# Normalising the attention maps of the odd layer on ScalarE instead of VectorE

## The diff under test

In every attention, and not in the even one alone, ScalarE normalises the maps of a round, behind the copies of the transposed maps of the round before. VectorE signals the reciprocals and goes on; only the maps of kind 2, which the even attention alone has, are still multiplied by VectorE. As the condition on the phase is dropped, the two moba attentions (4 maps each) change in the same way as the odd one (16 maps).

```diff
@@ act_attention
                     act.eng.wait_ge(pt_ready, m["t"] + 1)
-                for m in ms[2 * k:2 * k + 2] if phase == "even" else ():
+                for m in ms[2 * k:2 * k + 2]:
                     act_normalise(act, m)
@@ dve_attention
-                    if phase == "even":
-                        dve.tell(nc.vector.reciprocal(st[:, 6:8], st[:, 2:4]), s["token_scale"])
-                        if m["diff"] != 2:
-                            continue
-                        dve.eng.wait_ge(probs_done, m["g"])
-                    else:
-                        dve.do(nc.vector.reciprocal(st[:, 6:8], st[:, 2:4]))
-                    if m["diff"] == 2:
-                        dve.do(nc.vector.tensor_scalar(st[:, 6:8], st[:, 6:8], lam, None, ALU.mult))
+                    dve.tell(nc.vector.reciprocal(st[:, 6:8], st[:, 2:4]), s["token_scale"])
+                    if m["diff"] != 2:
+                        continue
+                    dve.eng.wait_ge(probs_done, m["g"])
+                    dve.do(nc.vector.tensor_scalar(st[:, 6:8], st[:, 6:8], lam, None, ALU.mult))
                     for it in range(NT):
                         pr = probs[:, m["g"] % 4, it, 0:sources(m, it)]
-                        if m["diff"] == 2:
-                            ins = nc.vector.scalar_tensor_tensor(pr, pr, st[:, 6 + it:7 + it],
-                                                                 probs[:, (m["g"] - 1) % 4, it], ALU.mult, ALU.add)
-                        else:
-                            ins = nc.vector.tensor_scalar(pr, pr, st[:, 6 + it:7 + it], None, ALU.mult)
+                        ins = nc.vector.scalar_tensor_tensor(pr, pr, st[:, 6 + it:7 + it],
+                                                             probs[:, (m["g"] - 1) % 4, it], ALU.mult, ALU.add)
```

## The program it belongs to

```python
def odd_mixer(h, w_in, w_out, sink):
    ...
    m, l, acc = banded_attention(q, k, v, slopes, 1, C_HALF_WINDOW)   # scores, row max, exp, row sum, product with v
    M = jnp.maximum(m, sk)
    e = jnp.exp(m - M)
    y = acc * e[..., None] / (l * e + jnp.exp(sk - M))[..., None]
    ...
    return (y * jax.nn.silu(g)) @ w_out
```

## The kernel as it stood

| | us |
|---|---|
| median of 3 runs (1266.09 to 1266.29) | 1266.11 |
| the profiled execution, its own time | 1266.28 |
| its span in the trace | 1264.5 |
| TensorE busy (98% of the span) | 1239.9 |
| VectorE busy (65%) | 820.8 |
| ScalarE busy (55%) | 695.9 |
| TensorE's share of the chain that ended last | 92% |

### Its profile

How to read it: one execution, slowest core, us unless ns; L and a number is a source line. 1 busy time by engine, 2 the same in 40 slices (tenths; PEclk the granted TensorE clock), 3 DMA queues, 4 the chain that set the end, 5 groups by cost and what they waited for, 6 DMA issues and landing times.

```text
span 1264.5 us, 24521 instructions
## 1 busy us (share of the span) xinstructions
PE 1239.9 (98%) x10360; PEld 1120.6 (89%) x10360; DVE 820.8 (65%) x1219; ACT 695.9 (55%) x910; POOL 99.0 (8%) x83
## 2 busy tenths in 40 slices
PE   6999999999999999999999999999999999999998
PEld 5998999889999999899888888999999999888886
DVE  5455766886866879766655545766868857555533
ACT  4468546865856667245544435756567345544433
POOL 0000000000000330230000000000430130000000
PEclk9999999999999999999999999999999999999999
DMA  9867765624434433225555554444443235555552
GB/s 383 315 248 275 262 231 199 253 90 167 167 135 167 167 134 134 70 101 186 180 182 185 195 180 169 172 151 167 154 147 103 100 101 183 180 187 191 175 171 96
DMA packets 35102, 222.92 MB, mean 176 GB/s; under 512 B 3888, under 2 KB 8240, under 8 KB 9264
## 3 DMA queue, kind: packets, MB, share of 16 engines
q1 hardware_dynamic: 31104, 215.97, 48.6%
q10 hardware_dynamic: 3888, 5.38, 1.2%
HBM read 220.28 MB, written 1.05 MB: 175 GB/s over the span
## 4 chain that ended last, share of the span: by engine, by line
PE 92%; DVE 3%; DMA 2%; ACT 1%; issue 1%; POOL 0%; ACTq 0%; SPq 0%; DVEq 0%
PE pj L663 62%; PE yv L663 14%; PE sc L663 10%; PE tp L663 4%; DMA big<-weights 1%; DVE ring_rounded L781 1%; PE tp L506 1%; PE tp L2086 1%; DVE att_area L600 1%; DMA xT<-x_t 0%; ACT att_area L552 0%; ACT probsT L1752 0%; DVE att_area L631 0%; ACT w_split L772 0%; ACT L552 0%
## 5 line engine op out<-in xcount | busy, mean ns | idle before, releaser
L781 DVE TENSOR_TENSOR ring_rounded<-ring,w_split 128x2048 fp32r<-128x2048 f32 x105 | 245.8, 2347 | 62.2 <-ACT w_split L772 58.6
L2323 DVE TENSOR_TENSOR ring_rounded<-ring,big_rounded 128x2048 fp32r<-128x2048 f32 x66 | 151.3, 2292 | 108.1 <-ACT big_rounded L2199 107.9
L772 ACT CAST w_split<-ring 128x2048 fp32r<-128x2048 f32 x105 | 200.3, 1908 | 29.6 <-PE pj L663 20.3
L663 PE MATMUL pj<-h_split,w_split 128*128 128x256 f32 x1264 | 172.8, 287 | 1.1 <-DVE h_split L2713 0.9
L663 PE MATMUL pj<-h_split,ring_rounded 128*128 128x256 f32 x1264 | 165.7, 281 | 1.3 <-DVE ring_rounded L781 1.3
L663 PEld LDWEIGHTS pj<-h_split,w_split 128*128 128x128 f32 x1264 | 156.5, 189 | 7.6 <-issue 6.4
L663 PEld LDWEIGHTS pj<-h_split,ring_rounded 128*128 128x128 f32 x1264 | 155.9, 188 | 3.0 <-DVE ring_rounded L781 1.9
L2199 ACT CAST big_rounded<-ring 128x2048 fp32r<-128x2048 f32 x66 | 126.2, 1912 | 50.5 <-PE pj L663 48.3
L663 PE MATMUL pj<-hT_rounded,w_split 128*128 128x256 f32 x1136 | 147.5, 281 | 0.0
L663 PEld LDWEIGHTS pj<-hT_rounded,w_split 128*128 128x128 f32 x1136 | 139.8, 188 | 0.6 <-DVE hT_rounded L2718 0.4
L663 PE MATMUL sc<-big_rounded 128*128 128x512 f32 x176 | 67.8, 391 | 0.0
(11 more groups left out here) (396 smaller groups left out, 2128.6 us busy)
## 6 DMA issues: line engine op xcount, KB each, us to landing
ring<-weights SPq DMA_DIRECT2D x178, 1024.0 KB, 4.9
big<-weights SPq DMA_DIRECT2D x22, 1024.0 KB, 8.8
first_block<-biases ACTq DMA_DIRECT2D x26, 192.0 KB, 5.0
first_block<-biases SPq DMA_DIRECT2D x6, 192.0 KB, 8.7
xT<-x_t SPq DMA_DIRECT2D x1, 1024.0 KB, 5.1
con<-constants SPq DMA_DIRECT2D x1, 897.0 KB, 6.7
aux<-small SPq DMA_DIRECT2D x1, 832.0 KB, 11.2
out_t<-scr SPq DMA_DIRECT2D x3, 256.0 KB, 2.4
```

What stands on the lines that cost most here:

```text
L663: return nc.tensor.matmul(out, lhsT, rhs, start=start, stop=stop, skip_group_check=True)
L772: act.post(nc.scalar.copy(high_home(w), ring[:, in_ring(idx)]), s["w_high"])
L781: dve.post(nc.vector.tensor_tensor(ring_r[:, at], ring[:, at], high_home(w).bitcast(F32), ALU.subtract), s["w_low"])
L2323: dve.tell(nc.vector.tensor_tensor(w_low(t, i), w, value(w_high(i)), ALU.subtract), s["ffn_low"])
```

## Expected

TensorE was taken to bound the kernel where the change acts, 19.69 and 20.00 us busy of 20. Losses of 1.0 + 1.5 + 1.0 = 3.5 us, less 0.55, gave about 3 us: 1269.1 us, range 1266.0 to 1272.0.

## Timing with the edit

Run time went up by 0.75%.

The changed kernel takes 1275.90 us (median of 4 runs, 1275.57 to 1276.06) against 1266.1 us before: a ratio of 1.0075, 95% interval 1.0062 to 1.0087. It is 9.8 us slower; the forecast was 3 us slower, with a range that ended at 1272.0.

A forecast was written before the change was run, and what follows sets the result against it.

The forecast's parts named there:

- ScalarE's load: Rounds of the odd attention: 6.8 us busy plus 2.04 for the passes is 8.9 us, over TensorE's 8.8; ScalarE falls behind.
- At first that is hidden: Earlier rounds: ScalarE's lag does not show, as maps normalised by 258.55 us are transposed only at 261.35.
- Less 0.55 us for a low part: Taken off the 3.5 us sum: a 0.55 us wait for a VectorE low part that a later TensorE no longer sees.
- The first round, 1.0 us: No turned copies to hide behind; a 0.74 us DVE pair per map becomes four serial passes, costing about 1.0 us.
- The short round, 2.5 us: Where filling work is shortest: passes end 1.0 us after the transposes' start, plus about 1.5 us of carried lag.
- The small attentions: The other layers' two small attentions should hide their passes, ScalarE being only 10.66 us of 20 busy in one stretch.
- The relief of VectorE: Strongest way to the other side: lag stays hidden, unloaded VectorE delivers low parts sooner, ending at about 1265.0 us.

## Afterwards

### Why the prediction was wrong

The prediction had the direction and the engine, and a third of the size: 3 us forecast, 9.8 measured.

**The main cause.** ScalarE's in-order queue has no room for the new passes in the odd attention, and what stands behind them there, the tanh of the gate, holds VectorE up as well. With VectorE's multiplication by that tanh moved behind the bias of the scores and the low part of the next weights, so that TensorE waited only for ScalarE's own pace, ScalarE's rounds lasted 9.4 to 9.8 us, where TensorE had needed 8.8, and the kernel took 1274.12 us. With the passes cut to 16 of 256 columns, and so by 0.8 us a round, the time fell from 1275.90 to 1271.62 us; with both edits it was 1268.62. Of the 9.7 us by which the span grew, 6.2 are time that TensorE spent without work, and 3.5 are products that ran slower, behind its longest waits, at half the clock.

**ScalarE's load: right, and a little low.** It was put at 8.9 us a round or more, from the mean busy time of a stretch, 6.8 us a round, plus 2.04 for the passes. The four passes took 2.21 us. Besides, ScalarE stands still 0.41 us in a round while its queue issues a transfer of biases, which busy time leaves out. With both, 8.9 becomes 9.5; the four measured rounds took 9.6 on average. The rest is that the mean of a stretch is not one full round.

**"At first that is hidden": the step that failed.** The prediction looked at what TensorE takes from ScalarE directly, transposed copies and normalised maps, and found over 2 us of slack. It missed the third way: VectorE multiplies each gate by ScalarE's tanh, and the bias of the scores and the low part of the next weights (what their rounding leaves, which TensorE's third product needs) are queued behind that multiplication. The tanh came behind the passes, VectorE stood still 4.10 us in the round of the third pair of maps (at most 1.0 us before), and TensorE 2.09 us for the low part. When the scores of the last pair began, TensorE was already 7.8 us behind its time of before (272.07 against 264.25; 0.4 of it from before this attention), where the prediction had lost the 1.0 us of the first round. With the passes in the rounds whose projection is a gate alone the kernel took 1270.18 us, with the same number in the other rounds alone 1267.47, against 1266.51 before.

**"Less 0.55 us for a low part": wrong in sign.** That wait went, and so did one of 0.31 us, but new ones came: 3.0 us of waits for low parts against 1.3.

**The first round, 1.0 us: right.** The first transposes waited 0.77 and 0.51 us, against 0.35 before.

**The short round, 2.5 us: right in size, in part by luck.** Between the scores of the last two rounds TensorE has only 4.98 us of work. The prediction had 1.0 us there for transposes that come before their passes end, and 1.5 us of lag carried in. TensorE waited 1.41 us for a bias, which belongs to the way through VectorE that the prediction missed, and 2.09 us for the copies, against 0.98 us for the copies before: 2.5 us more. The transposes themselves waited for nothing.

**The clock: not thought of.** Behind the two longest groups of waits the granted clock fell to 0.50, which is 1.2 GHz, for 3.41 us each; 16 products, most of them at this level, took 3.23 us in the place of 2.06. What that is worth depends on who sets the pace. Behind the first wait it brought nothing: with constant products filling the waits TensorE was 1.6 us earlier at the start of a projection two rounds later, and then waited 1.99 in the place of 0.66 us for a low part, behind which the clock fell again for 3.41 us; what the last round gained by its full clock went into that, and the kernel took 1275.65 us against 1275.90, intervals overlapping. Behind the second, in the last round, TensorE waits for nobody: the work up to the next value products took 9.55 us with the stretch at half clock, and 7.74 and 7.67 us in the two kernels where constant products kept the clock full, so it costs about 1.8 us where it stands. By the Trainium skill, "TensorE: Matmul & The Clock Gate", section "Terms", the penalty is about the throttled time times one minus the ratio, which for one stretch of 3.41 us would be an estimated 1.7 us. The trace agrees for the second stretch, with 1.8 us. For the first it comes near the 1.6 us by which TensorE was ahead for two rounds, but not near the 0.25 us by which the kernel was faster.

**The small attentions: right.** Changed alone they left the kernel at 1266.46 us beside 1266.51.

**The relief of VectorE: a small gain, and hidden.** It lost 16.0 us of work, but where the tanh came late it had less to do and started later. With the passes on ScalarE only in the rounds without a gate, the waits for low parts were 0.3 us against 1.3 before.

### What to carry to other kernels

Before work is moved to an engine, add up one full round of that engine by its instructions, with the gaps in which its queue issues transfers, and compare it with the round of the engine that sets the pace; busy time leaves these gaps out, and the shortest round is where the lag comes out. Then look at what stands behind the new work in that engine's queue and who waits for it, and at what stands behind the waiting instruction in the other queue: here the way ran from a pass on ScalarE over a tanh, a product and a low part on VectorE to TensorE. Where a later engine in such a chain sets the pace, speed won on the one in front is given back at the next wait, the clock's too; where the faster engine sets the pace itself, it counts.

### What the runs showed of the hardware

In the changed kernel the granted clock of TensorE fell to half for 3.41 us behind a wait of 2.09 us, and once more in the last round; it stayed full in these places when constant products that nobody reads filled the waits. Behind a wait of 3.55 us, in the kernel with VectorE's multiplication moved, it was at half for 6.83 us. A constant product of 128x128x128 took 0.23 us (18 in 4.18 us).

Issuing one transfer from ScalarE's queue took 0.33 us and kept ScalarE still for 0.41 us between two instructions; it doesn't count as busy.

ScalarE's pass over 128x256 took 508 ns and four in a row 2.21 us; over 128x16 the shortest took 307 ns and four 1.41 us. By the Trainium skill, "ScalarE: Activation LUTs", section "What ACT_TABLE_LOAD costs", an element of a row costs 0.833 ns, so 240 fewer would save an estimated 200 ns; the measured 201 ns agrees. Most of a short pass is a fixed cost, which is why cutting 15 of 16 columns took only a third of the time.
